# Attention output channel-major with the KV groups in TensorE's column halves, and probabilities normalised before their transposes

**Trace summary.** One profiled execution on the slowest core, in us unless ns is written; L12 is line 12 of the kernel. 1 busy time (PEld: TensorE's weight loads), 2 busy tenths in 40 slices (PEclk: granted clock), 3 DMA queues, 4 the chain that ended last, 5 costly groups with the idle time before them and its releaser, 6 DMA issues.

```text
span 1747.2 us, 22453 instructions
## 1 busy us (share of the span) xinstructions
PE 1659.8 (95%) x7504; PEld 1369.0 (78%) x7504; DVE 1353.6 (77%) x1503; ACT 1170.9 (67%) x1385; POOL 43.2 (2%) x59
## 2 busy tenths in 40 slices
PE   6869999999999999999999999999999999999985
PEld 6658788877887777788888888888888888888874
DVE  4775455456597566798998998998998989989975
ACT  4465444445577655777787777887877877777764
POOL 0200000000001400000000000000000000000000
PEclk8979999999899679999999999999999999999998
DMA  8314555544545116699999999999999999999970
GB/s 288 114 68 157 168 184 178 193 145 128 201 145 205 49 51 227 218 369 332 358 376 343 352 369 327 374 371 326 370 353 340 373 338 356 368 347 351 375 266 37
DMA packets 230720, 458.15 MB, mean 262 GB/s; under 512 B 9216, under 2 KB 9728, under 8 KB 230528
## 3 DMA queue, kind: packets, MB, share of 16 engines
q1 hardware_dynamic: 228688, 451.33, 72.2%
q0 software_dynamic: 1008, 4.19, 0.7%
q10 hardware_dynamic: 960, 1.82, 0.3%
HBM read 456.26 MB, written 1.05 MB: 262 GB/s over the span
## 4 chain that ended last, share of the span: by engine, by line
PE 89%; DVE 5%; ACT 4%; issue 1%; DMA 1%; POOL 0%; DVEq 0%; SPq 0%; ACTq 0%; POOLq 0%
PE ps L1699 27%; PE ps L1701 27%; PE ps L1700 27%; PE ps L1907 2%; DVE wlo L1083 1%; PE ps L2119 1%; PE ps L1681 1%; PE ps L2047 1%; DMA raw<-in_e_w_in_dram 1%; ACT segs L908 0%; PE ps L2050 0%; PE ps L2137 0%; PE ps L2138 0%; DVE aT_lo L1330 0%; DVE cv L1426 0%
## 5 line engine op out<-in xcount | busy, mean ns | idle before, releaser
L1607 DVE TENSOR_TENSOR wlo<-raw,whi 128x1024 fp32r<-128x1024 f32 x666 | 790.1, 1221 | 88.6 <-ACT whi L989 68.9
L989 ACT ACTIVATE whi<-raw 128x1024 fp32r<-128x1024 f32 x666 | 692.3, 1058 | 134.8 <-PE ps L1701 134.1
L1699 PE MATMUL ps<-whi,xT_hi 128*128 128x512 f32 (+2 forms) x1248 | 493.6, 396 | 9.9 <-DVE xT_lo L1294 2.8
L1700 PE MATMUL ps<-wlo,xT_hi 128*128 128x512 f32 (+2 forms) x1248 | 489.8, 392 | 0.0
L1701 PE MATMUL ps<-whi,xT_lo 128*128 128x512 f32 (+2 forms) x1248 | 489.6, 392 | 0.0
L1083 DVE TENSOR_TENSOR wlo<-raw,whi 128x1024 fp32r<-128x1024 f32 (+2 forms) x192 | 226.9, 1201 | 175.8 <-ACT whi L595 174.8
L595 ACT ACTIVATE whi<-raw 128x1024 fp32r<-128x1024 f32 (+2 forms) x192 | 194.4, 1026 | 200.1 <-PE ps L1701 187.8
L1699 PEld LDWEIGHTS ps<-whi,xT_hi 128*128 128x128 f32 x1248 | 241.0, 193 | 60.3 <-DVE xT_lo L1294 3.0
L1701 PEld LDWEIGHTS ps<-whi,xT_lo 128*128 128x128 f32 x1248 | 240.6, 193 | 49.4
L1700 PEld LDWEIGHTS ps<-wlo,xT_hi 128*128 128x128 f32 x1248 | 240.8, 193 | 47.1
L1699 PE MATMUL ps<-whi,aT_hi 128*128 128x512 f32 x560 | 226.6, 405 | 7.2 <-DVE aT_lo L1330 7.2
(11 more groups left out here) (326 smaller groups left out, 1237.0 us busy)
## 6 DMA issues: line engine op xcount, KB each, us to landing
raw<-in_o_exp_wd_dram SPq DMA_DIRECT2D x112, 1024.0 KB, 7.3
raw<-in_o_exp_wg_dram SPq DMA_DIRECT2D x111, 1024.0 KB, 7.0
raw<-in_o_exp_wu_dram SPq DMA_DIRECT2D x110, 1024.0 KB, 7.0
raw<-in_o_w_in_dram SPq DMA_DIRECT2D x20, 1024.0 KB, 5.3
raw<-in_e_ffn_wg_dram SPq DMA_DIRECT2D x14, 1024.0 KB, 5.0
raw<-in_e_ffn_wu_dram SPq DMA_DIRECT2D x14, 1024.0 KB, 5.0
raw<-in_e_ffn_wd_dram SPq DMA_DIRECT2D x14, 1024.0 KB, 5.0
raw<-in_e_w_in_dram SPq DMA_DIRECT2D x8, 1024.0 KB, 10.8
```

Of the source, the lines that this page charges most:

```text
L989: a.activation(whi[:, q % SPL, :, :], landing(s, e_is_first, i, n)[:, k:k + HK, :], ACT.Copy).then_inc(s.hi_done, 1)
L1607: v.tensor_tensor(wlo[:, q % SPL, :, :], landing(s, peeled, i, i - base)[:, k:k + HK, :], whi[:, q % SPL, :, :], ALU.subtract).then_inc(s. ...
L1699: pe.matmul(out_ap, lh, rh, start=first, stop=False)
L1700: pe.matmul(out_ap, lh, rl, start=False, stop=False)
```

**Old kernel.**

| | us |
|---|---|
| median of three runs | 1749.35 |
| the profiled execution, its span | 1747.2 |
| TensorE busy | 1659.8 (95%) |
| VectorE busy | 1353.6 (77%) |
| ScalarE busy | 1170.9 (67%) |
| share of TensorE in the chain that ended last | 89% |

**Computes.**

```python
def even_layer(h, ...):
    u = rmsnorm(h, mix_norm) @ w_in
    q, k, v, qi, ki, wi, xg, xr = _split(u, ...)      # 8 heads of 64, 2 KV groups
    o_a = dsa_mixer(q, k, v, qi, ki, wi)
    o_b = rglru_mixer(xg, xr, ...)                    # recurrence, 512 channels
    h = h + jnp.concatenate([o_a, o_b], axis=-1) @ w_out
    ...

def dsa_mixer(...):                                   # per block of 128 queries
    score = jnp.einsum('bth,bths->bts', wib, jax.nn.relu(s_idx))
    _, sel = lax.top_k(score, n_sel)                  # 64 keys of each query
    logits = jnp.einsum('btkgd,btskd->btkgs', qg, kg) * HEAD_DIM ** -0.5
    logits = jnp.where(valid[:, :, None, None, :], logits, -jnp.inf)
    probs = jax.nn.softmax(logits, axis=-1).astype(v.dtype)
    o = jnp.einsum('btkgs,btskd->btkgd', probs, vg)
```

**Patch.** The probabilities are divided by their sum on VectorE (`shares`, one call for each step), and `turn_probs` on TensorE waits for that. The transposes are laid out by block of keys, steps 2 and 3 have a buffer each (`prT_b`), and the product with the values has the values as the stationary operand: 512 columns wide, KV group 0 to partitions 0 to 63 and group 1 to 64 to 127, one call for each tile. Its output is already channel-major, in the banks of the group `o_attn`, so that `attended` and the four-block transposes of its result fall away. The rows of the output weight are permuted on the host to match. On VectorE `shares(0)` and `shares(1)` stand ahead of `masked(2)`, `shares(2)` and `shares(3)` and the four split half panels behind the recurrence's product with `xc`. The sequence of calls on ScalarE is unchanged: `exps(2)`, `turned_probs(2)`, `exps(3)`, the recurrence's root, `turned_probs(3)`.

```diff
--- before.py
+++ after.py
@@ -249,6 +249,7 @@
     prT_at = place.at
     relu = place("relu", [P, IDXH, SEQ])
     prT = Place(nc, prT_at)("prT", [P, 8, P])
+    prT_b = kqT[:, 4:8, :].rearrange("p k (t c) -> p (k t) c", c=P)
     wi2 = place("wi2", [P, NT, IDXH])
     score = place("score", [P, NT, SEQ])
     work = place("work", [P, SEQ])
@@ -382,9 +383,8 @@
         gate_ps, gate_sb = sem("gate_ps"), sem("gate_sb")
         lru_a, lru_b1, lru_bs, lru_gelu = sem("lru_a"), sem("lru_b1"), sem("lru_bs"), sem("lru_gelu")
         lru_y, lru_hi, lru_lo = sem("lru_y"), sem("lru_hi"), sem("lru_lo")
-        lg_ps, lg_sb, pr_sb = sem("lg_ps"), sem("lg_sb"), sem("pr_sb")
+        lg_ps, lg_sb, pr_exp, pr_sb = sem("lg_ps"), sem("lg_sb"), sem("pr_exp"), sem("pr_sb")
         pt_ps, pt_sb = sem("pt_ps"), sem("pt_sb")
-        o_ps, o_sb = sem("o_ps"), sem("o_sb")
         fw_ps, fw_sb = sem("fw_ps"), sem("fw_sb")
         cv_raw, cv_done = sem("cv_raw"), sem("cv_done")
         bk_ps, bk_sb = sem("bk_ps"), sem("bk_sb")
@@ -701,22 +701,20 @@
                 for j in range(4):
                     ins = a.activation(probs[:, s % 2, j, 0:keys], probs[:, s % 2, j, 0:keys], ACT.Exp,
                                        bias=nmax[:, s, j:j + 1], accum_out=rsum[:, s, j:j + 1])
-                ins.then_inc(pr_sb, 1)
+                ins.then_inc(pr_exp, 1)
 
             def turned_probs(s):
                 a.wait_ge(pt_ps, s + 1)
                 n = 4 * (s // 2 + 1)
                 if s == 0:
-                    src = ps[:, 2, :]
+                    dst, src = prT[:, 0:4, :], ps[:, 2, :]
+                    a.wait_ge(ix_relu, 4)
                 elif s == 1:
-                    src = ps[:, 3, :]
+                    dst, src = prT[:, 4:8, :], ps[:, 3, :]
                 else:
-                    src = ps[:, 2:4, :].rearrange("p b c -> p (b c)")
-                if s:
-                    a.wait_ge(o_ps, s)
-                else:
-                    a.wait_ge(ix_relu, 4)
-                a.activation(prT[:, 0:n, :], src.rearrange("p (k c) -> p k c", k=n), ACT.Copy).then_inc(pt_sb, 1)
+                    dst, src = (prT[:, :, :] if s == 2 else prT_b), ps[:, 2:4, :].rearrange("p b c -> p (b c)")
+                    a.wait_ge(tp_ps, GROUP["o_attn"] + 1)
+                a.activation(dst, src.rearrange("p (k c) -> p k c", k=n), ACT.Copy).then_inc(pt_sb, 1)
 
 
             for n, (dst, bias) in enumerate(((gr, par("lru_ba")), (gi, par("lru_bx")))):
@@ -1231,13 +1229,13 @@
                                             ALU.mult, ALU.add))
                 v.tensor_reduce(nmax[:, s, :], dst, AX, ALU.max, negate=True).then_inc(lg_sb, 1)
 
-            def attended(t):
-                v.wait_ge(pr_sb, 2 * t + 2)
-                v.wait_ge(o_ps, 2 * t + 2)
-                step(v.reciprocal(rinv[:, 2 * t:2 * t + 2, :], rsum[:, 2 * t:2 * t + 2, :]))
-                r = rinv[:, 2 * t:2 * t + 2, :].rearrange("p a b -> p (a b)").unsqueeze(2).to_broadcast([P, HEADS, HD])
-                v.tensor_tensor(hn[:, t, 0:HEADS * HD].rearrange("p (h d) -> p h d", h=HEADS),
-                                ps[:, 4 + t, :].rearrange("p (h d) -> p h d", h=HEADS), r, ALU.mult).then_inc(o_sb, 1)
+            def shares(s):
+
+                keys = (s // 2 + 1) * P
+                v.wait_ge(pr_exp, s + 1)
+                step(v.reciprocal(rinv[:, s, :], rsum[:, s, :]))
+                p_s = probs[:, s % 2, :, 0:keys]
+                v.tensor_tensor(p_s, p_s, rinv[:, s, :].unsqueeze(2).to_broadcast([P, 4, keys]), ALU.mult).then_inc(pr_sb, 1)
 
             rounds = NSEL // 8
             splits(ends[chunks["q"].last])
@@ -1270,8 +1268,9 @@
             masked(1)
             best(1, range(rounds // 2, rounds))
             kept(1)
+            shares(0)
+            shares(1)
             masked(2)
-            splits(ends[chunks["xg"].last] + SPL)
             masked(3)
 
 
@@ -1281,6 +1280,9 @@
             step(v.tensor_tensor(aa, la[:, :, :], la[:, :, :], ALU.mult))
             v.scalar_tensor_tensor(gr[:, :, :], aa, 1.0, gr[:, :, :], ALU.add, ALU.mult).then_inc(lru_b1, 1)
             step(v.tensor_tensor(gi[:, :, :], gi[:, :, :], xc[:, :, :], ALU.mult))
+            shares(2)
+            shares(3)
+            splits(ends[chunks["xg"].last] + SPL)
             v.wait_ge(lru_bs, 1)
             step(v.tensor_tensor(gi[:, :, :], gi[:, :, :], gr[:, :, :], ALU.mult))
             for k in range(LRU_K):
@@ -1288,12 +1290,8 @@
             step(ins)
             v.wait_ge(lru_gelu, 1)
             v.tensor_tensor(la[:, :, :], aa, xgT[:, :, :], ALU.mult).then_inc(lru_y, 1)
-            v.wait_ge(lru_y, 1)
-            attended(0)
             v.wait_ge(lru_hi, 1)
             v.tensor_tensor(xT_lo[:, 4:8, :], la[:, :, :], xT_hi[:, 4:8, :], ALU.subtract).then_inc(lru_lo, 1)
-
-            attended(1)
             splits(ends[chunks["xg"].last] + SPL + 2)
             for t in range(NT):
                 group_lo(GROUP["o_attn"] + t, xT_lo[:, 0:4, tok(t)], xT_hi[:, 0:4, tok(t)])
@@ -1826,22 +1824,25 @@
                 pe.wait_ge(pr_sb, s + 1)
                 if s >= 2:
                     pe.wait_ge(pt_sb, s)
-                for j in range(4):
-                    for kb in range(t + 1):
-                        n = j * (t + 1) + kb
-                        bank = 2 + s if t == 0 else 2 + n // 4
-                        ins = pe.transpose(ps[:, bank, (n % 4) * P:(n % 4 + 1) * P], probs[:, s % 2, j, tok(kb)], ident)
+                for kb in range(t + 1):
+                    for j in range(4):
+                        bank = 2 + s if t == 0 else 2 + kb
+                        ins = pe.transpose(ps[:, bank, j * P:(j + 1) * P], probs[:, s % 2, j, tok(kb)], ident)
                 ins.then_inc(pt_ps, 1)
 
-            def attend(s):
-                t, g = s // 2, s % 2
-                pe.wait_ge(pt_sb, s + 1)
-                for j in range(4):
-                    hd = 4 * g + j
-                    for kb in range(t + 1):
-                        ins = pe.matmul(ps[:, 4 + t, hd * HD:(hd + 1) * HD], prT[:, j * (t + 1) + kb, :],
-                                        u[:, kb, U_V + g * HD:U_V + (g + 1) * HD], start=(kb == 0), stop=(kb == t))
-                ins.then_inc(o_ps, 1)
+            def attend(t):
+
+                pe.wait_ge(pt_sb, 2 * t + 2)
+                for kb in range(t + 1):
+                    for g in range(KVH):
+                        if t == 0:
+                            heads = prT[:, 4 * g:4 * g + 4, :]
+                        else:
+                            heads = (prT, prT_b)[g][:, 4 * kb:4 * kb + 4, :]
+                        ins = pe.matmul(ps[g * HD:(g + 1) * HD, bank(GROUP["o_attn"] + t), :],
+                                        u[:, kb, U_V + g * HD:U_V + (g + 1) * HD], heads.rearrange("p k c -> p (k c)"),
+                                        start=(kb == 0), stop=(kb == t))
+                ins.then_inc(tp_ps, 1)
 
             logits(0)
             logits(1)
@@ -1855,11 +1856,9 @@
             logits(2)
             logits(3)
             attend(0)
+            turn_probs(2)
+            turn_probs(3)
             attend(1)
-            turn_probs(2)
-            attend(2)
-            turn_probs(3)
-            attend(3)
 
             def out_part(half, k0, midway=None):
 
@@ -1871,9 +1870,6 @@
             pe.wait_ge(lru_lo, 1)
             pe.wait_ge(lg_sb, 4)
             out_part(0, KS)
-            pe.wait_ge(o_sb, NT)
-            for t in range(NT):
-                turn(GROUP["o_attn"] + t, blocks(hn[:, t, 0:HEADS * HD], 4))
             out_part(1, KS)
             pe.wait_ge(tp_lo, GROUP["o_attn"] + 2)
             out_part(0, 0)
@@ -2209,6 +2205,8 @@
         chan(f["o_conv_b"]), row(f["o_dt_bias"]), row(f["o_a_log"]), row(f["o_d_skip"]),
         f["o_router"].reshape(DM // P, P, NE).transpose(1, 0, 2).reshape(P, -1)], axis=1)
 
+    pairs = f["e_w_out"][:HEADS * HD].reshape(KVH, HEADS // KVH, HD, DM).transpose(1, 0, 2, 3).reshape(HEADS * HD, DM)
+    f["e_w_out"] = np.concatenate([pairs, f["e_w_out"][HEADS * HD:]], axis=0)
     w = {name: dram(name, f[name]) for name in _WEIGHTS}
     x = dram("x", f["x"].reshape(SEQ, DM))
     p = dram("p", f["p"].reshape(2, SEQ, PLE))
```

**After the run.** Slower: a run takes 0.52% more time than it did.

| | before | after |
|---|---|---|
| median of ten executions, us | 1749.21 | 1759.94 |
| lowest and highest, us | 1747.07, 1755.28 | 1751.68, 1761.07 |
| the profiled execution, its span, us | 1747.2 | 1758.4 |
| mean granted clock of that execution | 0.960 | 0.958 |

The changed kernel takes 1.0052 times as long, with a 95% interval of 1.0041 to 1.0063. The two profiled executions differ by 11.2 us, the medians by 10.7 us. The ratio is not the quotient of the medians (1.0061) but is estimated from all executions: it stands for 9.1 us, its interval for 7.2 to 11.0 us.

The account below looks back on a forecast made before the run. VectorE's ordered program was taken as the bound in the attention stretch; +9.1 us at the output projection's start less 0.87 us of transposes gave +8.2 us, and 1757.3 us was predicted, range 1753 to 1761 us.

Parts of the forecast that it names:

- VectorE's ordered program: Attention stretch: this, not TensorE, is the bound; almost no idle time from 105.9 us to the projection's release at 127.3 us.
- serial chain: Middle of VectorE's program: division 2 1.45, transposes up to 1.97, copy 1.00, exponentials 2.08, division 3 1.45, gaps 0.2 us.
- the divisions of steps 0 and 1: On VectorE, in the idle 4.53 us before step 2's logits; transposes and next logits wait behind them: +2.0 us.
- The sum in the first layer: +9.1 us at the start of the output projection, less 0.87 us of transposes: +8.2 us.
- the middle: VectorE from step 2's masking to the projection: two divisions and the wait, less the root's wait, +7.1 us.
- the root's wait that disappears: VectorE's 1.05 us wait for the recurrence's root goes away: -1.05 us.
- output transposes: The eight transposes of the attention output, removed by the change, lie on the path: -0.87 us.
- Later stages: Behind the attention: a stream led by TensorE that should only shift, with no further term.
- wide product: Product with the values, under the splits: costs nothing; may raise the clock, 0.50 at the projection's start, somewhat; little given.
- The strongest way to the other side: Expert stage, bound by weight transfers running ahead, swallows the delay: about 1749 us; within 0.2% was given 7%.

**Why the prediction was right, and where it fell short.**

**What set the time where the change acts.** The prediction said that VectorE's ordered program is the bound in the attention stretch, not TensorE. So it was: the first product of the output projection waited for the low part of the recurrence, which VectorE makes at the end of its work there, before (127.27 us) and after (135.24 us).

**The main cause.** The prediction named a serial chain: division of step 2 on VectorE, its transposes on TensorE, the copy on ScalarE, the exponentials of step 3 behind that copy, the division of step 3, with the splits and the recurrence standing behind it. The changed kernel shows it as one wait of 5.08 us on VectorE, between the end of division 2 at 116.9 us and the start of division 3 at 121.98 us, filled by 1.97 us of transposes, 1.02 us of copy and 2.07 us of exponentials. The forecast had 1.97, 1.00 and 2.08 us. With only ScalarE's order altered (the exponentials of step 3 and the root ahead of the copy) that wait vanished, the projection started 6.6 us sooner and the kernel took 1754.9 us instead of 1759.9 us. Of these 6.6 us, 5.2 us lie behind the masking of step 2 and are the wait; the rest is the clock at the logits. With only the four splits moved into the wait, the start came 3.7 us sooner (2.6 us of it behind the masking) and the kernel took 1753.9 us. With the divisions left out it took 1747.6 us, against 1749.5 us of the kernel before beside it. The table counts from the end of the key selection's last mask operation in the profiled executions, and gives the whole by the ratio over all executions:

| kernel | first product of the projection, us | copy behind the projection, us | the whole against before, us |
|---|---|---|---|
| before | 25.87 | 49.14 | |
| changed | 34.93 | 57.45 (+8.3) | +9.1 (7.2 to 11.0) |
| ScalarE's order altered | 28.30 | 49.47 (+0.3) | +1.9 (-0.9 to 4.5) |
| splits moved into the wait | 31.21 | 52.65 (+3.5) | +4.2 (1.9 to 6.5) |
| divisions left out | 26.47 | 48.25 (-0.9) | -1.2 (-3.7 to 1.0) |
| before, with a bare delay | 34.42 | 56.90 (+7.8) | +11.5 (8.6 to 14.7) |

In all rows but the last the whole agrees, within its interval, with the delay at the copy. This main cause is shown: the divisions and the order in which the engines reach them. Of the 9.1 us at the start of the projection, 2.2 us came with the divisions of steps 0 and 1, 2.9 us are those of steps 2 and 3, and 4.0 us are the wait of 5.08 us less the 1.05 us for the root that it replaced. The channel-major product costs nothing that can be measured. The Trainium skill, in "PSUM — Partial Sum Buffer", section "Engine vs sequencer instructions", says that the queues of ScalarE and VectorE are strictly first in, first out; the trace agrees, since the exponentials of step 3, whose input had been ready since 111.9 us, started at 119.89 us, behind the copy.

**The sum in the first layer.** Forecast: +2.0 us for the divisions of steps 0 and 1 ahead of the transposes. Measured: masking of step 2 began 6.7 us after the last mask operation instead of 4.5 us, +2.2 us. That these agree is partly luck: with the same two divisions there it was 5.3 us with ScalarE's order altered and 5.7 us with the splits moved, +0.8 and +1.1 us, with the logits at a higher clock. Forecast for the middle: two divisions, the wait and the root's wait that disappears, +7.1 us. Measured from that masking to the projection: 28.19 us against 21.34 us, +6.9 us, which is two divisions of 1.45 us, plus 5.08, less 1.05 us. The removed product of VectorE, 0.69 us, gave nothing back, and the prediction rightly counted nothing for it: it had stood in the wait for ScalarE's high part, which is now 1.12 us instead of 0.16 us. Forecast for the output transposes: -0.87 us. Measured from the projection's start to the next turn: 22.52 us against 23.27 us, -0.75 us. Together +8.3 us, where 8.2 us was forecast. Added to the 1749.35 us before, that sum gives 1757.6 us; the prediction put down 1757.3 us and gave no reason for the 0.3 us between.

**The step that fell short.** The prediction said: "Later stages are a stream led by TensorE and should only shift." In the profiled executions they did not only shift. The median grew by 10.7 us and the time was 1759.94 us, inside the range of 1753 to 1761 us but 2.6 us above the forecast of 1757.3 us. Between the two profiled executions the second layer's expert stage and all behind it lost 5.9 us, after the first layer's later stages had won back 1.9 us. It is the clock: from the norm ahead of that expert stage (680.66 and 686.00 us) to the last norm (1739.68 and 1750.91 us) the same 4661 recorded products kept TensorE busy for 1032.2 us before and 1039.0 us after. At the start of the last projection the same products took 0.39 us before (1715 us) and 0.63 us in the changed kernel (1725 us), at 2.4 and 1.2 GHz. It is no work of the change: the kernel before with 7.8 us of bare delay at the same place took 13.4 us more by the median. Nor does it need a delay: the kernel with ScalarE's order altered was level with the kernel before at 681 us, within 0.3 us, and 5.7 us behind at 1740 us. What stays open is why one execution meets the half clock longer than another in those stages, and whether the change makes it more frequent. Even the kernel before ranged from 1746.4 to 1755.8 us in 29 executions, and of the changed kernel's ten, eight lay between 1759.8 and 1761.1 us and two at 1751.7 and 1753.1 us. So the 8.3 us are shown. The 2.4 us by which the median grew beyond them were not forecast, and they are not separated from nothing: the interval of the ratio, 7.2 to 11.0 us, holds 8.3 us. That they are the clock of later stages is argued from single executions, not shown for the medians.

**The clock at the projection.** The prediction gave the wide product little credit for it, as TensorE idles again behind it. The product ended at 130.2 us and TensorE idled 5.0 us; the clock was back at 1.0 from 132 to 134 us, and 0.50 from 136 us on. So it was right to give this no term. How long the half clock lasts at that start does differ between executions: about 5.3 us before, 5.7 us after, and about 3 us with ScalarE's order altered, whose copy behind the projection came 1.4 us sooner by it.

**The strongest way to the other side**, expert weights that swallow the delay, did not occur. The delay was still there at its end: the norm ahead of that stage came 5.3 us later than before in the profiled execution, and the copy of its last turned tokens (1684.25 and 1692.24 us) 8.0 us later.

**What to carry to other kernels.**

When an operation is put between two steps of a pipeline that crosses three engines, write down each engine's order and look for a step that now waits for a result while a later, independent step stands behind it: here one exchange of calls on ScalarE gave back 5 us of waiting, about as much as the four divisions themselves take on VectorE (twice 0.9 and twice 1.45 us). Work that is ready anyway, like the splits, can stand in such a wait, if nothing behind it needs what the wait held up: here 2.6 of 5.08 us came back, as VectorE then waited twice 0.93 us for ScalarE. For differences of about 0.5% of this program, the width in which 29 executions of one kernel lay, compare the time of a landmark near the change and not only the whole: the clock of unrelated stages moved the total by some 6 us between executions that stood level before them.

**What the runs showed of the hardware that was not expected.**

Products with 64 stationary columns whose outputs lie in the two halves of the partitions ran side by side. Timeline of TensorE in the changed kernel, tile 1's product with the values, `prT` holding group 0 and `kqT` group 1:

```profile
127.47 1.06 PE L1842 MATMUL ps<-prT,u 128*64 128x512 f32 x1
...
127.47 1.06 PE L1842 MATMUL ps<-kqT,u 128*64 128x512 f32 x1
...
128.32 1.06 PE L1842 MATMUL ps<-prT,u 128*64 128x512 f32 x1
...
128.33 1.06 PE L1842 MATMUL ps<-kqT,u 128*64 128x512 f32 x1
...
129.18 1.06 PE L1842 MATMUL ps<-kqT,u 128*64 128x512 f32 x1
```

Both of a pair start within 0.01 us, and the next pair 0.85 us later, all at half clock. Tile 1 needed 3.7 us in this way (126.56 to 130.24 us), both groups of heads; in the kernel before one group alone, the products of step 3, took 3.68 us from 120.78 us on, at half clock too. The Trainium skill, in "TensorEngine Tiling (Array Packing)", section "Tiling Modes", says that such tiles operate independently and can load and multiply in parallel; the trace agrees, with the pairs above.

A delay on one engine can cost more than its length. In the kernel that held nothing new but 7.8 us of delay, the median grew by 13.4 us (11.5 us by the ratio, 8.6 to 14.7 us); in its profiled execution the excess arose behind the delay in identical code, 3.2 of 5.4 us more than 1500 us later. The Trainium skill, in "TensorE: Matmul & The Clock Gate", section "What's actually happening", says that the clock follows how busy TensorE has been; the rows of this case agree, since the low clock lies behind idle stretches: in the changed kernel TensorE idled 7.26 us ahead of the last transposes at 1718.8 us, and the clock was 0.50 from 1716 us on. They do not tell why the length of the low clock differs from one execution to the next: before the change TensorE idled 7.46 us ahead of the same transposes at 1709.5 us, they took 3.67 us in both, and yet the projection behind them started at 1.00 (1714 to 1716 us), while with the change it started at 0.50 (1724 to 1726 us).
